# A two-layer decoder trunk on eight cores: each weight block loaded in four transfers in place of one

## What was changed

A block is loaded by four transfers, each of a quarter of the block's k-tiles: two k-tiles (2 KB of each partition's row, 256 KB in all) for a block of eight, a quarter of the range rounded down for a block of six. All four count up the slot's one semaphore, and a consumer waits until all four have landed.

```diff
+PARTS = 4
...
         def wait_loaded(eng, b):
-            eng.wait_ge(w_loaded[w_slot[b]], 16 * w_count[b])
+            eng.wait_ge(w_loaded[w_slot[b]], 16 * PARTS * w_count[b])
...
-                sp.dma_start(WS[w_slot[b]][:, 0:kt], weights[offsets[b]:offsets[b + 1]]
-                             .rearrange("(p k n) -> p k n", p=P, k=kt)).then_inc(w_loaded[w_slot[b]], 16)
+                stream = weights[offsets[b]:offsets[b + 1]].rearrange("(p k n) -> p k n", p=P, k=kt)
+                for part in range(PARTS):
+                    ks = slice(part * kt // PARTS, (part + 1) * kt // PARTS)
+                    sp.dma_start(WS[w_slot[b]][:, ks], stream[:, ks]).then_inc(w_loaded[w_slot[b]], 16)
```

## What the kernel has to compute

```python
def reference(x, c, positions, ada_w, ada_b, norm1_w, w_in, ..., ffn_w_down, final_norm_w):
    ...
    c_act = jax.nn.silu(c)
    for l in range(DEPTH):
        mod = (c_act @ ada_w[l] + ada_b[l])[:, None, :]
        sh1, sc1, g1, sh2, sc2, g2 = jnp.split(mod, 6, axis=-1)
        h = rms_norm(x, norm1_w[l]) * (1 + sc1) + sh1
        proj = h @ w_in[l]                                   # 1024 x 5376
        q, k, v, z, gates = jnp.split(proj, [Q_END, K_END, V_END, Z_END], axis=-1)
        ...
        y_attn = sliding_window_attention(q, k, v, attn_sinks[l])
        y_sgu = spatial_gating(jax.nn.gelu(z, approximate=False), ...)
        gate_a, gate_b = jnp.split(jax.nn.sigmoid(gates), 2, axis=-1)
        merged = gate_a * (y_sgu @ proj_a[l]) + gate_b * (y_attn @ proj_b[l])
        x = x + g1 * (merged @ w_out[l])
        h2 = rms_norm(x, norm2_w[l]) * (1 + sc2) + sh2
        x = x + g2 * conv_ffn(h2, ffn_w_gate[l], ffn_w_up[l], ..., ffn_w_down[l])   # 1024 -> 2816 -> 1024
    return rms_norm(x, final_norm_w)
```

## Baseline

| | |
|---|---|
| time, median of 3 runs | 682.17 us (680.85 to 683.27) |
| profiled execution, span of its slowest core (core 1) | 679.7 us |
| spans of the eight cores | 665.9 to 679.7 us, granted TensorE clock 0.944 to 0.958 |
| PE (TensorE) busy | 578.0 us, 85% |
| VectorE busy | 411.2 us, 60% |
| ScalarE busy | 230.7 us, 34% |
| DMA, main queue | 35,600 packets, 195.89 MB, 87.3% of the time of 16 engines |
| weight transfers | 126 of 1 MB (median 12.6 us from issue to landing), 8 of 768 KB (13.8 us) |
| chain that ended last | PE 77%, DMA 7%, issue 7%, VectorE 4%, SyncE's queue 3% |

### Profiler output for the unedited kernel

How to read it: one execution, slowest core, us unless ns; L and a number is a source line. 1 busy time by engine, 2 the same in 40 slices (tenths; PEclk the granted TensorE clock), 3 DMA queues, 4 the chain that set the end, 5 groups by cost and what they waited for, 6 DMA issues and landing times.

```text
span 679.7 us, 14604 instructions; the slowest of 8 cores (665.9 to 679.7 us)
## 1 busy us (share of the span) xinstructions
PE 578.0 (85%) x6220; PEld 548.2 (81%) x6220; DVE 411.2 (60%) x907; ACT 230.7 (34%) x481; POOL 15.8 (2%) x30
## 2 busy tenths in 40 slices
PE   0429999999999999499999989959969857698895
PEld 0229999988889999399999979959958656688785
DVE  2788747788768454788888779977245401242212
ACT  1436121134322001466766374355122300122211
POOL 0000001021000000000000100000001000000000
PEclk9959999999999999789999989978999998888999
DMA  8999999987899999448787999999699999979950
GB/s 228 340 348 301 339 286 342 332 270 254 248 333 337 339 326 324 179 143 256 254 253 230 274 339 349 324 335 360 192 319 334 334 357 302 344 264 337 336 238 16
DMA packets 36096, 197.38 MB, mean 290 GB/s; under 512 B 5056, under 2 KB 5440, under 8 KB 19520
## 3 DMA queue, kind: packets, MB, share of 16 engines
q1 hardware_dynamic: 35600, 195.89, 87.3%
q10 hardware_dynamic: 432, 0.56, 0.4%
HBM read 196.18 MB, written 0.26 MB: 289 GB/s over the span
## 4 chain that ended last, share of the span: by engine, by line
PE 77%; DMA 7%; issue 7%; DVE 4%; SPq 3%; ACT 1%; ACTq 0%; DVEq 0%
PE PS L660 32%; PE PS L640 14%; DMA WS<-weights 7%; PE PS L641 6%; PE PS L678 6%; SPq L515 3%; PE PS L586 3%; PE PS L745 3%; PE PS L744 3%; PE PS L746 3%; PE PS L757 2%; PE PS L613 2%; DVE WL L976 1%; PE PS L597 1%; PE PS L731 1%
## 5 line engine op out<-in xcount | busy, mean ns | idle before, releaser
L660 PE MATMUL PS<-HF,WS 128*64 128x66 f32 (+1 forms) x2240 | 151.9, 253 | 15.5 <-issue 12.8
L660 PEld LDWEIGHTS PS<-HF,WS 128*64 128x64 f32 (+1 forms) x2240 | 143.4, 154 | 26.5 <-issue 24.3
L986 DVE CUSTOM_DVE_ANT_0 ADA<-ADA,COND 128x1024 f32<-128x1024 f32 x80 | 95.8, 1222 | 34.1 <-DMA ADA<-ada 34.1
L802 ACT ACTIVATE WH<-WS 128x2048 fp32r<-128x2048 f32 (+1 forms) x44 | 82.3, 1875 | 92.4 <-DMA WS<-weights 92.3
L640 PE MATMUL PS<-H,WH 128*128 128x392 f32 x352 | 105.2, 370 | 4.2 <-DVE H L1050 4.2
L976 DVE TENSOR_TENSOR WL<-WS,WH 128x2048 fp32r<-128x2048 f32 (+1 forms) x44 | 98.1, 2236 | 0.1
L641 PE MATMUL PS<-H,WL 128*128 128x196 f32 x352 | 90.1, 256 | 0.0
L640 PEld LDWEIGHTS PS<-H,WH 128*128 128x128 f32 x352 | 67.7, 192 | 4.6 <-issue 4.6
L641 PEld LDWEIGHTS PS<-H,WL 128*128 128x128 f32 x352 | 68.9, 196 | 0.0
L640 PE MATMUL PS<-FF,WH 128*128 128x388 f32 x176 | 52.4, 369 | 3.3 <-issue 3.3
L895 ACT ACTIVATE SM<-SM,NMX 128x257 f32<-128x257 f32 (+2 forms) x48 | 22.6, 471 | 91.8 <-DVE NMX L1253 91.8
(11 more groups left out here) (131 smaller groups left out, 792.8 us busy)
## 6 DMA issues: line engine op xcount, KB each, us to landing
WS<-weights SPq DMA_DIRECT2D x126, 1024.0 KB, 12.6
ADA<-ada SPq DMA_DIRECT2D x96, 512.0 KB, 13.2
WS<-weights SPq DMA_DIRECT2D x8, 768.0 KB, 13.8
LN<-ln SPq DMA_DIRECT2D x2, 1024.0 KB, 16.2
X<-x SPq DMA_DIRECT2D x1, 1296.0 KB, 19.0
MIXW<-mixw SPq DMA_DIRECT2D x2, 512.0 KB, 15.1
MIXB<-mixb SPq DMA_DIRECT2D x1, 784.0 KB, 12.4
CST<-consts SPq DMA_DIRECT2D x1, 768.0 KB, 28.4
```

What stands on the lines that cost most here:

```text
L660: ins = mm(PS[p0:p0 + width, 2 * u.slot + j, 0:n], WS[w_slot[b]][:, k, c:c + width], src[:, done + k, c0:c0 + n], start=done + k == 0, sto ...
L802: A(WH[:, piece(b), 0:kt], WS[w_slot[b]][:, 0:kt], ACT.Copy).then_inc(w_hi, 1)
L986: v.tensor_tensor_reduce(tile, tile, COND[:], 1.0, 0.0, ALU.mult, ALU.add, accum_out=ADA_SUM[:, n:n + 1]).then_inc(ada_sum, 1)
```

## Expected

The prediction took layer 1 as bound by the weight stream and layer 0 as led by PE. Terms of 9 us from 510 us on, 3 at the start and 3 in two waits made 15 us, so 697 us, range 683 to 724.

## Measured

Slower: a run takes 3.2% more time than it did.

The kernel with four transfers per block takes 703.95 and 706.21 us in its undisturbed runs: a ratio to the kernel before of 1.0321, with a 95% interval of 1.0279 to 1.0363, so about 22 us slower. (The median of all four runs is 711.14 us; two of them, like all four runs of the experiment with the change in layer 0 alone, had cores at a lower granted clock, near 0.905 in place of 0.94, and are not compared.) The forecast of 697 us named the right direction; the loss is half as large again as the 15 us that it gave.

A forecast was written before the change was run, and what follows sets the result against it.

The forecast's parts named there:

- The bound in layer 1, and the price of a row: Layer 1, 510 to 651 us: bound by the weight stream; 2 KB rows cost 7% more, extrapolated from 2.3% for 4 KB.
- In 85 to 460 us the slack takes it: Layer 0, where PE leads: idle DMA time absorbs the dearer bytes, so nothing is added beyond the two waits.
- 3 at the start: Blocks at the start of the kernel: estimated to add 3 us.
- two waits for a weight transfer: Weight transfers of 13 and 15 us in the chain of waits, queued behind others: together 3 us more.
- The term of layer 1: 510 to 651 us: 7% of 141 us is 10 us, of which 9 kept for the DMA share of 0.93.
- The rival that fell: Whole stream limited by memory all cores share, not packets: time stays at 682 us, within 0.3%; chance of same 0.13.

The follow-up runs named there:

- the two padded layouts: Four transfers of 2 KB rows, with 256 bytes of padding after each 2 KB (1.0205) or 1 KB after each 8 KB row (1.0213), against the kernel before.

## Review

### Why the direction was right and the size was not

The cause of the loss of 3.2% (1.028 to 1.036, about 22 us): the rows of 2 KB. Reading each block in 2 KB rows costs 2.0% of the time whether it is one transfer (a ratio to the kernel before of 1.0200) or four (1.0205), while four transfers of whole 8 KB rows cost nothing (0.9998, 0.9976 to 1.0021). The other 1.1% is the layout from which the change reads them: with 1 KB of padding behind each 8 KB row, which makes the pitch 9 KB, the same four transfers took 1.0213 (1.0165 to 1.0260), without it 1.0320 (1.0270 to 1.0371).

**The bound in layer 1, and the price of a row: right.** The prediction said that the weight stream bounds layer 1 and that small rows make it about 7% dearer, from a stretch of the kernel before in which 4 KB rows cost 2.3% more per MB than 8 KB rows. In a stretch of layer 1 with nothing but weight blocks the price went from 47.0 to 50.8 us of engine time per MB, 8%, on the slowest cores. The packet records show the reason: medians of 309, 159, 84 and 46 ns for 8, 4, 2 and 1 KB, so some 9 ns for each packet on top of its bytes.

**"In 85 to 460 us the slack takes it": wrong, and the step that failed.** The prediction read a DMA share of 0.94 from 85 to 230 us and of 0.87 from 290 to 460 us as slack that would swallow the dearer bytes. It left layer 0 with 6 us: 3 at the start, and 3 in two waits for a weight transfer, at 260 and 428 us. Layer 0 lost about 15 us: 0.6 up to its first product, 3.0 in that, 6.0 in the two stages up to its MLP, 1.2 in the MLP's split blocks and 4.4 in its down projection. So the two waits lay in the right stages, which cost some 10 us in place of 3, and what was put at nothing cost some 4 us.

The share was an average over two kinds of stretches. From 288 to 397 us of the kernel before it was 0.78, from 397 to 449 us, where the wait at 428 us lies (in the down projection, not between the layers), it was 1.00; from 209 to 255 us it was 1.00 again, and this stretch began inside the window that read 0.94. Where the stream is at 1.00 there is no room for dearer bytes: as an estimate from the 8%, 4.2 us in the 52 us of the one stretch and 3.7 us in the 46 us of the other. The stretch at 397 us grew from 52.1 to 57.7 us, and the stage that waits for the blocks behind the other from 33.6 to 38.0 us. PE had been 1.00 busy in the stretch at 209 us and hid the lateness until the next stage. The idle DMA engines of another stage do not give it back, since there the stream may not run farther ahead than its slots. Of the 109 us from 288 to 397 us SyncE waited 98.2 us for matmuls to free a slot (total, times, longest us):

```profile
SPq L540 <- PE PS L641: 98.2, 21, 19.6
```

**The term of layer 1: right in kind, twice too large.** 9 us were forecast for the stretch from 510 us on; with the change in the blocks of layer 1 alone the kernel took 1.0060 (1.0039 to 1.0081) of the time of before, 4 us. The end of the program does not follow the end of the stream one to one: on the slowest cores the last weight transfer was issued at 677.2 us in place of 643.4 us, 34 us later, and the kernel ended 22 us later. It was issued 36 us before the end of the program before the change and 25 us before it after; that this lead took up the rest is argued, not shown. The total came nearer than its terms: some 9 us too little for layer 0 and some 4 us too much for layer 1 in part cancel, which is luck.

**What the prediction did not see.** The pitch. It took a 2 KB row for a 2 KB row wherever it lies; a quarter of each row, read at a pitch of 8 KB, cost 1.1% more than at 9 KB. The pitch does not excuse the step on slack: with the two padded layouts, at 1.0205 and 1.0213, layer 0 still ended 9.5 and 9.8 us later, not 6. The Trainium skill, page DMA: Bandwidth & Descriptors, section Latency and other measured facts, reports for copies between HBM tensors a rate of 207 GB/s at a row pitch of 512 KiB and half of that at 4 and 8 MiB, which at 4 MiB comes back with 4 KiB of padding, and it gives channel aliasing as an unverified inference. The run here agrees only in that padding gave time back, at a much smaller pitch and with a much smaller loss; the padding also moved the start of every block, and no run here shows the mechanism.

**The rival that fell.** The prediction's other side was a stream limited by a memory that all cores share, in which row size would not matter. Four times the packets at the same bytes cost 2.0%, so it matters.

**The rival that the profile itself suggested.** After the change SyncE's queue is 16% of the chain of waits, where it was 3%, its issues of weight blocks take 587 ns in place of 328, and a transfer lands 7.6 us after its issue in place of 12.6. With whole rows in four transfers the slow issues and the early landings are still there (594 ns, 8.2 us), the time is that of before and SyncE's queue is 4% of the chain. With four transfers of 2 KB rows it is 15% of the chain at the pitch of 8 KB and 8% at 9 KB. So its place in the chain goes with the shape and layout of the bytes, and not with the number of transfers alone.

The whole-row run bears on a rule of the Trainium skill, page DMA: Bandwidth & Descriptors, section Bandwidth, to make transfers of 1 MiB or more, which stands beside a table of transfers issued from GpSimd. Here the measurement decides: with several transfers from SyncE always in flight in the saturated stretch, 256 KB were as good (0.9998), as long as the rows stayed whole.

### What to carry to other kernels

Where a stream of transfers bounds a stage, cut it across partitions rather than along the row: the count of transfers was free here, the length of a contiguous row was not. Read the DMA share in stages cut where the program changes, not in round windows; an average of 0.87 was one stretch at 0.78 and one at 1.00, and the second lost 4.4 us to the first's 1.2. An issuing engine that turns up in the chain with slow issues need not be the cause; keep its count of transfers and change the shape of the bytes before blaming it.

### What the runs showed of the hardware

- The median packet took 309, 159, 84 and 46 ns for 8, 4, 2 and 1 KB, in every kernel that has packets of that size; the means were 385, 199, 108 and 48 ns (8 and 4 KB before, 2 and 1 KB after).
- How long SyncE took to issue a weight transfer went with its form: a median of 328 ns for 1 MB in rows of 8 KB, 551 ns (at least 539) for 1 MB in rows of 2 KB, 587 ns for 256 KB in rows of 2 KB and 594 ns (at least 468) for 256 KB in rows of 8 KB. The last cost no time (0.9998).
- SyncE had at most 12 to 14 transfers in flight in the kernel before and after the change, and 21 to 23 with whole rows in four transfers.
- Reading 2 KB out of each 8 KB row at a pitch of 8 KB cost 1.1% of this kernel's time against a pitch of 9 KB (1.0320 and 1.0213 on one chip), with the blocks' starts moved by the padding.
